# Cached attention of a hybrid decoder step: a new order of its parts, and the sums of the probabilities made by VectorE

### What does this kernel compute?

```python
def moba_sample(q, k_new, v_new, cache_k, cache_v, page_table, layer):
    ...
    idx, ok = moba_select(q, kmean, n_full)          # the 3 best blocks of 256 keys, per head and query
    ...
    s_sel = jnp.einsum('bqhd,bhqnkd->bhqnk', q, k_sel, preferred_element_type=jnp.float32) * scale
    s_sel = jnp.where(ok[..., None], s_sel, -jnp.inf).reshape(B, H, T, -1)
    ...
    s_own = jnp.einsum('bqhd,bkhd->bhqk', q, k_own, preferred_element_type=jnp.float32) * scale
    s_own = jnp.where(causal, s_own, -jnp.inf)
    o = sparse_softmax_attend(s_sel, v_sel, s_own, v_own)

def sparse_softmax_attend(s_sel, v_sel, s_own, v_own):
    n = s_sel.shape[-1]
    p = jax.nn.softmax(jnp.concatenate([s_sel, s_own], axis=-1), axis=-1)
    o = jnp.einsum('bhqn,bhqnd->bqhd', p[..., :n].astype(v_sel.dtype), v_sel)
    return o + jnp.einsum('bhqm,bmhd->bqhd', p[..., n:].astype(v_own.dtype), v_own)
```

### Which lines change?

The accumulator of the samples' exponentials is left out; `totals` instead reduces the probabilities on VectorE, in four pieces of two blocks and one of the own block. `totals` moves ahead of the copies of the turned probabilities in the second to fourth pair, and `scores_out` waits for it. TensorE turns the probabilities right behind the values of the pair before, and the pick and the second of the strewn pieces come after; the lists of the fills, ScalarE and VectorE follow. In `mix` VectorE normalises the prompt's rows first. One exponential of the GLA part goes ahead of a score copy.

```diff
@@ -214,11 +214,8 @@
         FILLS += key_fills(1, 2) + point_fills(_m + 2) + [("own", 1)]
         FILLS += key_fills(1, 3) + point_fills(_m + 3)
         continue
-    FILLS += point_fills(_m) + point_fills(_m + 1)
-    if _i:
-        PAGE_GROUPS += [("v", _i - 1, g, 1) for g in range(4)]
-        FILLS += [("pick", _i - 1)]
-    FILLS += [("p", _i, q) for q in range(5)]
+    PAGE_GROUPS += [("v", _i - 1, g, 1) for g in range(4)]
+    FILLS += point_fills(_m) + [("p", _i, q) for q in range(5)] + [("pick", _i - 1)] + point_fills(_m + 1)
     for _j in range(4):
         if _i + 1 < NPAIR:
             PAGE_GROUPS += [("k", _i + 1, _j, bi) for bi in range(2)]
@@ -1435,13 +1432,11 @@
                     scores(1, 3)
                     continue
                 point(m0)
-                if i:
-                    for g in range(4):
-                        values(i - 1, 1, g)
+                for g in range(4):
+                    values(i - 1, 1, g)
+                turn_probs(i)
+                pick_heads(i - 1)
                 point(m0 + 1)
-                if i:
-                    pick_heads(i - 1)
-                turn_probs(i)
                 for j in range(4):
                     if i + 1 < NPAIR:
                         if j == 3:
@@ -1642,6 +1637,7 @@
 
                 act.wait_ge(s_dve, 4 * i + j + 1)
                 if i >= 1:
+                    act.wait_ge(rinv_ready, i)
                     wait_fill(("p", i - 1, 4))
                 act_(prob[:, 512 * j:512 * (j + 1)], B[j % 2][:, :]).then_inc(s_act, 1)
 
@@ -1655,8 +1651,8 @@
                         act.wait_ge(rinv_ready, i)
                 for n in range(lo, hi):
                     v = prob[:, BLK * n:BLK * (n + 1)] if n < NBLK else prob_own[:, 0:NS]
-                    act_(v, v, ACT.Exp, scale=HD ** -0.5, bias=nbias[:, n:n + 1],
-                         accum_out=sums[:, n:n + 1]).then_inc(exp_done, 1)
+                    act_(v, v, ACT.Exp, scale=HD ** -0.5, bias=nbias[:, n:n + 1]
+                         ).then_inc(exp_done, 1)
 
             def probs_act(i):
                 for q in (2, 3):
@@ -1836,20 +1832,19 @@
                     continue
                 point(m0)
                 exps(i, 0, 9)
+                probs_act(i)
+                out_high(i - 1)
                 point(m0 + 1)
-                if i:
-                    out_high(i - 1)
-                probs_act(i)
                 if i + 1 < NPAIR:
                     for j in range(4):
                         keys_act(i + 1, j, 0)
                         keys_act(i + 1, j, 1)
                         if j < 2:
                             point(m0 + 2 + j)
-                        scores_out(i + 1, j)
                         if (i, j) == (2, 2):
                             act.wait_ge(act_step, step.base + step.k)
                             act_(gv, gv, ACT.Exp, scale=-0.5).then_inc(go_r, 1)
+                        scores_out(i + 1, j)
                 else:
                     point(m0 + 2)
                     point(m0 + 3)
@@ -2229,7 +2224,14 @@
 
             def totals(i):
 
+                for q in range(4):
+                    dve.wait_ge(exp_done, 9 * i + 2 * q + 2)
+                    dve.tensor_reduce(sums[:, 2 * q:2 * q + 2],
+                                      prob[:, 512 * q:512 * q + 512].rearrange("p (n k) -> p n k", n=2), X_AXIS, ALU.add
+                                      ).then_inc(dve_step, 1)
+                    step.k += 1
                 dve.wait_ge(exp_done, 9 * i + 9)
+                step(dve.tensor_reduce(sums[:, 8:9], prob_own[:, 0:NS], X_AXIS, ALU.add))
                 step(dve.tensor_reduce(ssum, sums, X_AXIS, ALU.add))
                 dve.reciprocal(rinv, ssum).then_inc(rinv_ready, 1)
 
@@ -2368,14 +2370,14 @@
 
             def mix(k):
 
+                if 1 <= k <= 4:
+                    prompt_norm(2 * (k - 1))
+                    prompt_norm(2 * (k - 1) + 1)
                 if 3 <= k <= 6:
                     prompt_low(k - 3)
                 if k <= 3:
                     prompt_max(2 * k)
                     prompt_max(2 * k + 1)
-                if 1 <= k <= 4:
-                    prompt_norm(2 * (k - 1))
-                    prompt_norm(2 * (k - 1) + 1)
                 if k == 12:
                     wait_fill(("po", 3))
                     dve.wait_ge(g_eb, 1)
@@ -2515,15 +2517,13 @@
                     continue
                 choose(i)
                 point(m0)
-                if i:
-                    own_heads(i - 1)
-                point(m0 + 1)
-                if i:
-                    out_low(i - 1)
+                own_heads(i - 1)
+                totals(i)
                 probs_dve(i, 0)
                 probs_dve(i, 1)
-                totals(i)
                 probs_dve(i, 4)
+                out_low(i - 1)
+                point(m0 + 1)
                 if i + 1 < NPAIR:
                     for j in range(4):
                         if j == 3:
```

### Where does the old version spend its time?

How to read it: one execution, slowest core, us unless ns; L and a number is a source line. 1 busy time by engine, 2 the same in 40 slices (tenths; PEclk the granted TensorE clock), 3 DMA queues, 4 the chain that set the end, 5 groups by cost and what they waited for, 6 DMA issues and landing times. The chain is left out here.

```text
span 885.1 us, 17068 instructions
## 1 busy us (share of the span) xinstructions
PE 841.2 (95%) x6877; PEld 749.4 (85%) x6877; DVE 543.1 (61%) x850; ACT 350.1 (40%) x501; POOL 27.7 (3%) x32
## 2 busy tenths in 40 slices
PE   5999999999999999999998999899999999999994
PEld 2599989989999599998666777689699999999993
DVE  1565464455665789685686564536876766555556
ACT  2432232333433445445556444443533333334341
POOL 0000000000000000000000000002000000000002
PEclk9999999999999999999999999999999999999997
DMA  9995979988846544536998999999565556535421
GB/s 318 326 282 181 267 231 282 250 243 233 259 137 220 193 144 143 173 126 223 384 335 316 388 385 358 324 378 301 157 182 158 160 155 191 161 99 164 132 66 59
DMA packets 208004, 200.96 MB, mean 227 GB/s; under 512 B 9601, under 2 KB 161293, under 8 KB 207798
## 3 DMA queue, kind: packets, MB, share of 16 engines
q1 hardware_dynamic: 206532, 196.04, 70.2%
q0 software_dynamic: 704, 2.49, 0.8%
q10 hardware_dynamic: 690, 1.35, 0.5%
HBM read 196.04 MB, written 3.80 MB: 226 GB/s over the span
## 5 line engine op out<-in xcount | busy, mean ns | idle before, releaser
L837 PE MATMUL B<-Hh,wh 128*128 128x320 f32 x864 | 257.7, 312 | 0.0
L838 PE MATMUL B<-Hl,wh 128*128 128x320 f32 x864 | 255.0, 309 | 0.0
L1917 DVE TENSOR_TENSOR wl<-raw,wh 128x2048 fp32r<-128x2048 f32 x90 | 206.6, 2297 | 78.9 <-ACT wh L1524 78.7
L1524 ACT ACTIVATE wh<-raw 128x2048 fp32r<-128x2048 f32 x90 | 172.0, 1912 | 127.4 <-PE B L842 92.0
L837 PEld LDWEIGHTS B<-Hh,wh 128*128 128x128 f32 x864 | 162.2, 188 | 7.3 <-DVE hf L2108 5.0
L838 PEld LDWEIGHTS B<-Hl,wh 128*128 128x128 f32 x864 | 162.3, 188 | 0.3
L842 PE MATMUL B<-Hh,wl 128*128 128x320 f32 x864 | 144.2, 309 | 0.0
L842 PEld LDWEIGHTS B<-Hh,wl 128*128 128x128 f32 x864 | 131.2, 188 | 0.0
L837 PE MATMUL B<-Gh,wh 128*128 128x320 f32 x352 | 104.4, 310 | 0.0
L838 PE MATMUL B<-Gl,wh 128*128 128x320 f32 x352 | 103.7, 308 | 0.0
L1524 ACT ACTIVATE sg<-B 128x320 f32<-128x320 f32 x46 | 20.1, 437 | 195.2 <-PE B L842 185.3
(11 more groups left out here) (303 smaller groups left out, 917.1 us busy)
## 6 DMA issues: line engine op xcount, KB each, us to landing
raw<-in_w_ffn_in SPq DMA_DIRECT2D x88, 512.0 KB, 6.8
raw<-in_w_ada SPq DMA_DIRECT2D x60, 512.0 KB, 5.6
ring<-in_cache_k SPq DMA_DIRECT2D x88, 256.0 KB, 5.1
ring<-in_cache_v SPq DMA_DIRECT2D x76, 256.0 KB, 5.1
raw<-in_w_ffn_out SPq DMA_DIRECT2D x32, 384.0 KB, 3.4
raw<-in_w_mix_in SPq DMA_DIRECT2D x24, 512.0 KB, 4.8
raw<-in_w_ffn_out SPq DMA_DIRECT2D x32, 320.0 KB, 4.1
M<-in_cache_v SPq DMA_DIRECT2D x18, 256.0 KB, 5.3
```

Of the source, the lines that this page charges most:

```text
L837: pe.matmul(out, w, xh[k], start=start and k == 0, stop=False)
L838: pe.matmul(out, w, xl[k], start=False, stop=False)
L1524: return act.activation(out, in_, func, **kw)
L1917: dve.tensor_tensor(dst, raw_view(n), f32(wh[:, wbuf(n), :]), ALU.subtract).then_inc(lo_ready, 1)
```

### How long did it take before?

| | |
|---|---|
| median of three runs | 888.26 us |
| lowest, highest | 886.41 us, 888.51 us |
| the profiled execution | 886.85 us |
| its span in the profile | 885.1 us |
| TensorE busy, share of the span | 841.2 us, 95% |
| VectorE busy | 543.1 us, 61% |
| ScalarE busy | 350.1 us, 40% |
| granted TensorE clock, mean | 0.99 |

### Faster or slower?

Change in run time: +0.36%.

The changed kernel takes 891.38 us (median of 22 runs, 888.87 to 895.05) against 888.24 us for the kernel before in the same session (22 runs). The ratio is 1.0036, with a 95% interval of 1.0024 to 1.0048: 3.1 us slower. The profiled execution has a span of 888.1 us, against 885.1 us before.

The account below looks back on a forecast made before the run. It took TensorE, nearly always busy in the cached attention, as the bound, delays of its operand copies being paid at the end: 2.5 + 1.4 + 1.9 + 1.2 - 1.3 - 2.6 = 3.1 us more, 891.3 us, between 886.0 and 895.5.

Parts of the forecast that it names:

- The direction and the mechanism: In cached attention, VectorE's four reductions, about 2.8 us a pair, precede the probability copies, so TensorE stalls at the pick; slower, chance 0.52.
- the third pair: TensorE stalls at the pick, which came without any idle time before it: about 1.9 us later.
- the first pair: Reductions stand ahead of the prompt's maxima and key copies; TensorE has five banks to run ahead in: 2.5 of 2.8 us charged.
- The gate's exponential: Moved ahead of the score copy into ScalarE's 3.92 us of idle time; next key copies had waited for it: 2.6 us return.
- The last pair: TensorE stalls at the pick: about 1.2 us later.
- The second pair: TensorE stalls at the pick, whose bank is that of the first copy of transposed probabilities: about 1.4 us later.
- The normalisations moved first: The prompt's rows, normalised first, fill part of VectorE's 4.05 us of idle time before the maxima: about 1.3 us back.
- ScalarE's part: ScalarE loses nine accumulator reads a pair at 191 ns, so a pair's last exponential ends at most 1.7 us sooner.
- The way to the other side: Reductions keep pace with exponentials, pick stalls no longer than removed prompt waits: 2.6 and 1.3 us gained, near 885 us.

### Why the prediction came out near the time, and where its steps missed

**The main cause** is that the sums of the probabilities, five reductions a pair that take VectorE some 2.6 us, stand ahead of the copies that TensorE waits for. With the sums back on ScalarE's accumulator and the rest of the change kept, the kernel took 886.46 us, 0.13% less than before (interval -0.31% to +0.05%), and TensorE's waits at the pick fell from 6.4 to 1.5 us. With the sums alone on VectorE, in the old order, it took 893.87 us, 0.86% more. With the same reductions behind the copies in the second to fourth pair, the loss shrank from 0.36% (0.24% to 0.48%) to 0.11% (-0.04% to +0.26%).

**The direction and the mechanism held.** The forecast said that the pick, which takes the bank of the first copy of the probabilities, would wait until VectorE had got through the reductions; the changed kernel waits there for 3.33, 1.14 and 1.93 us. For the way from the last scores of one pair to the first of the next it said 1.9 us more at the third pair, and 2.07 were measured; with the reductions behind the copies only 0.40 were left. The figure owes something to luck, since with the sums back on ScalarE the same way was 2.17 us longer than before: TensorE then waited there three times for the slower exponentials and 0.91 us for a value page. For the first pair it said 2.5 us; behind the reductions TensorE took 13.74 us from the second to the third quarter of the next pair's scores, against 11.92 before, 1.82 us more. A part of this may be ScalarE's, whose score copies also wait for the sums there, 2.94 us, which the forecast did not count; no run separates the two. That the forecast of 891.3 us came so near the 891.38 measured is luck: several terms were mis-sized, and their errors cancelled.

**The gate's exponential, said to give back 2.6 us, gave no gain that these runs resolve.** Its move ahead of a score copy did what was said at its own place: the stretch of TensorE around it became 4.1 us shorter, 2.55 of it the wait for key copies, the rest mostly a granted clock of 0.64 (564 to 568 us) that followed this wait in the profiled execution before. But then the value pages of the last pair weren't there: TensorE waited 3.2 us for them, with the DMA queues busy throughout (a share of 1.07, 376 GB/s, from 572 to 590 us). With this one move undone, these waits vanished and the time was 0.45% above the kernel before (0.23% to 0.67%) in place of 0.36%. The intervals overlap, so neither nothing nor the full 2.6 us is excluded; in the two profiled executions 2.59 us were saved at the move and 2.11 lost in the last pair, of which 1.3 us are idle time of TensorE and the rest goes with a lower granted clock. The weak step was to count a saving on TensorE as a saving at the end without asking when the next pages land.

**The last pair, said to lose 1.2 us, lost 3.1.** The wait at the pick is 1.93 us and those for pages are 3.2, but they take the place of other waits: TensorE's idle time there grew by 1.75 us, from 4.1 to 5.9. Some 1.3 us more are the granted clock, 0.57 from 580 to 584 us, where it was 1.00 before; the same value products took 3.65 us there in place of 2.38.

**The second pair, said to lose 1.4 us at the pick, of which the normalisations were to give 1.3 back, lost 2.55, by another way.** Between the last scores of the second pair and the first of the third the idle time is nearly the same, 3.8 us before and 3.7 after; it was four pieces and became mostly one of 3.33 us. Behind that one the granted clock fell to 0.59 (484 to 488 us) and 0.56 (488 to 492 us). From the pick to the next scores TensorE took 12.0 us; with the sums back on ScalarE the same work took 9.5 us, 0.4 of it idle, at full clock. So by this estimate the lower clock cost about 2.9 us. The Trainium skill (TensorE: Matmul & The Clock Gate, "What's actually happening") says of the clock that "the default state is throttled, and activity releases the throttle"; the trace agrees as far as it shows a fall behind the stall of 3.33 us, and none behind the four short ones at that place before. The length of a stall doesn't decide it alone: with the reductions behind the copies a stall of 2.34 us stood at this place, and the clock stayed at 1.00.

**The normalisations moved first, said to give back 1.3 us,** belong to a new order that ended TensorE's two waits for them, 0.62 and 1.35 us; the idle time returned at the pick. With the sums on ScalarE the way from the last scores of the second pair to the first of the third was 2.0 us shorter than before, so the new order has a gain there when the reductions don't take it. No run undid this move alone, so its own share is not shown.

**ScalarE's part was smaller than its bound.** The forecast let a pair's exponentials end at most 1.7 us sooner, nine times the 191 ns of an accumulator read. Only about 0.8 us showed, 0.09 a piece, since the read overlaps the exponential ahead of it. It was no term of the sum.

**The way to the other side,** near 885 us, asked that the reductions keep pace with the exponentials. They didn't: VectorE came to them at 481.13 us in the second pair, when the last exponential had ended at 480.8.

The Trainium skill (VectorE: DVE Perf Modes, "Rules for kernel authors") says of a reduction on the hot path "it's the slowest DVE op. Consider restructuring". Here one of 512 columns took 676 ns, and a copy of 512 columns out of PSUM 688 ns: it was no slower than the copies beside it, and the runs put the cost down to its place in VectorE's order.

### What carries over to other kernels?

Before work is shifted to an engine with idle time, look at what stands behind it in that engine's program: 2.6 us of reductions cost 0.11% behind the copies that TensorE waits for and 0.36% ahead of them, and the accumulator on the other engine had cost 0.09 us a piece. In a stage that the transfers nearly fill, a saving can be lost in part to pages that have not landed; look for a new wait on a DMA before counting it. And read the granted clock beside the stalls: it fell here behind one stall of 3.33 us that had taken the place of four short ones. Whether splitting a stall would help is not shown, as with the sums back on ScalarE the clock fell to 0.63 and 0.52 in the last pair behind waits of at most 1.2 us.

### What was not expected of the hardware?

The granted clock explains much of the spread of one and the same kernel. Of the 29 runs of the kernel before, the fastest (884.93 us) had a mean granted clock of 0.993 and the slowest (891.09 us) one of 0.981. And a dip doesn't follow a given stall each time: behind the wait of 2.55 us for key copies the clock was 0.64 in the profiled execution before, and stayed at 1.00 in that of the kernel with the gate's exponential put back, at the same place in the program. With the reductions behind the copies, the profiled execution lost some 3 us before the changed stage even began, with a clock of 0.50 from 24 to 32 us. So a single profile of this stage carries a couple of microseconds that are not the change's; a sum of terms read from two profiles has to be checked against the ratio of many runs.
